# Chunk inverse from 16-row blocks, with the norm factor of the first groups applied after the projection

## The chip, the cores and the metric

The kernel runs on all 8 cores of one Trainium2 chip. Every core runs the same program on its own part of the sequence; no data goes between cores. The metric is the device time of the slowest core in microseconds. Before the change the median of three runs is 678.66 us (676.48 to 678.98).

## The reference, cut to what matters

One decoder layer for a prompt of 2048 tokens (and 8 single sample tokens): a mixer with a gated delta rule and a chunked gate, then an MLP. All in fp32.

```python
h = rmsnorm(x, norm_mix_g)                      # x * rsqrt(mean(x*x) + eps) * gain
p = h @ w_in                                    # q, k, v, gate, a, b, u, v columns
q, k, v = silu(causal_conv(p[q k v]))           # 4 taps; q and k are then l2-normalised
gc = cumsum(gdec) per chunk;  decay[i,j] = exp(gc[i] - gc[j]) for i >= j
A = I + strictly_lower((k*beta) @ k.T * decay)
T = inverse(A)                                  # unit lower triangular, per chunk and head
u, w = T @ (v*beta), T @ (k*beta*exp(gc))
# over the chunks in order:
v_new = u - w @ S;  o = (q @ S)*exp(gc) + (q @ k.T * decay) @ v_new
S = S*exp(g_last) + (k*exp(g_last - gc)).T @ v_new
x = x + [rmsnorm(o)*silu(gate), u*spatial(v)] @ w_o
y = rmsnorm(x + square(relu(rmsnorm(x) @ w_up)) @ w_down)
```

## The kernel before, in words

Each core handles its own 256 tokens for all outputs, but runs the state recurrence over all tokens up to them: 8 groups of 256 tokens (16 chunks of 128 rows; NG = 8, C = 2, H = 4 heads, Q = 8 chunk-head pairs in a group). In the slots 0 to 191 TensorE projects k and v of each group (8 tiles of 128 features a group); from slot 192 on it streams weights for its own tokens: 16 tiles of q, v, u and gate, 8 of w_o (from slot 240), 32 of w_up, 32 of w_down.

A main tile is three passes in fp32r: an operand is split into a high part (ScalarE, a copy to fp32r, L639) and a low part (VectorE, a subtraction, L899), and TensorE adds low x high, high x low and high x high over 8 slices of 128 (`three`, L1259, the matmuls of L1262 to L1264). A tile is 24 matmuls of 256 to 258 columns in three thirds; a third is one slot.

The order of work on every queue is written out: `ORDER` gives each step of each engine a slot, and `plan` (L301) sorts them among the thirds of the tiles. TensorE runs its list in order, so a step that waits holds all that stands behind it; so do ScalarE, VectorE, GpSimd (POOL) and the DMA queue of SyncE (SP). Data is handed over by semaphores.

The head: x of group 0 (xraw, features on partitions) and the same tokens with tokens on partitions (xtok) are loaded. ScalarE squares xtok (L652), VectorE makes the rms factor (L925, for later groups POOL at L572), puts it on a diagonal (L930), TensorE spreads it over all partitions (`spread`, L1296), VectorE multiplies x with it and with the gain (`xn`, L949), and then x is split (x_hi, x_lo). `project_ab` (L1309) projects the eight gate columns from the scaled x. ScalarE evacuates each tile twice (`evacuate`, L709): scaled with the first convolution tap into y, and unscaled into a line buffer from which VectorE adds the other three taps (L910).

The chunk inverse: VectorE scales k k.T with its decay into nm (`scale_pairs`, L994). The four diagonal 32 x 32 blocks of each chunk-head pair go through DRAM (n_dram) into blk, one block per partition: 32 blocks for a group, 64 partitions for the two groups of a batch (L488). VectorE inverts them there by rows (`eliminate`, L1003): for each of 30 columns one product and one addition. The result goes through DRAM (t_dram) back into t32 (L494 to L506), 32 rows on 32 partitions. join1 to join4 put the blocks together: VectorE transposes t32 into U (L1029), TensorE multiplies by the off-diagonal blocks, to 64 rows (join1, join2) and to 128 rows (join3, join4), with copies by ScalarE (L753 to L775) and VectorE (L1035, L1042). Batches are the groups (0,1), (2,3), (4,5), 6 and 7.

The chunks run in order over S: read_state (TensorE k S, VectorE R, L1044), solve (TensorE U R, ScalarE copy w, L792), update_state (TensorE, then VectorE S, L1054). turn_v and turn_k are transposes on TensorE that ScalarE scales out into av and kd.

Own tokens: own_consts (L507) loads constants and a broadcast of the decay rows into gb once chunk 11's state is made; POOL and ScalarE turn it into exponentials (`own_decay`, L606 and L830), which `scores` needs. gate_out and sample_out write the input of w_o.

The second and third norm: own_sum adds the residual, ScalarE squares each of 8 slices (L877, L894), TensorE sums each over the features with a matmul with ones (L1559), 16 in all. `final_scale` (L1248) makes the last rms factor by a bit trick and three Newton steps (L101 to L108) and `final` scales and stores 8 slices, one DMA each (L556).

## Time and profile before

| | us |
|---|---|
| median of the runs | 678.66 |
| profiled execution | 679.21 |
| its span on the slowest core | 677.5 |
| spans of the eight cores | 667.8 to 677.5 |
| TensorE matmul busy | 605.7 |
| VectorE busy | 513.8 |
| ScalarE busy | 416.4 |
| first main matmul starts at | 18.09 |
| last main matmul starts at | 658.54 |

Busy time is the union of an engine's instructions. Matmuls are pipelined and their ends are modelled, so the length of one is more than the step to the next. Idle time is given with what ended it. The granted clock is a share of 2.4 GHz; the two levels are 1.2 and 2.4 GHz. SPq is the DMA queue of SyncE.

### The profile page before, as it was taken

Reading aid. Unit: us, or ns where it says so; the run is one execution under the profiler, and the core shown is the slowest. Engines: PE = TensorE matmul, PEld = TensorE weight load, DVE = VectorE, ACT = ScalarE, POOL = GpSimd, SP = SyncE. Lnnn points to the kernel's source line nnn. Section 1 sums busy time; section 2 is a strip of 40 time slices with the busy share of each in tenths; the row PEclk is TensorE's granted clock in tenths of the full one; section 3 lists DMA queues with packets and bytes.
Section 4 is the critical chain, followed back from the end, with each engine's and each line's share of the span. In section 5 each row is a group of like instructions: output and inputs, shape, how many; then the busy total and the mean of one; then the engine's idle time right before and its main releaser. Section 6 shows DMA issues by size and latency. Waiting matters only on the chain.

```text
span 677.5 us, 16235 instructions; the slowest of 8 cores (667.8 to 677.5 us)
## 1 busy us (share of the span) xinstructions
PE 605.7 (89%) x6270; PEld 580.7 (86%) x6270; DVE 513.8 (76%) x1273; ACT 416.4 (61%) x1077; POOL 94.7 (14%) x295
## 2 busy tenths in 40 slices
PE   1999998899999998988898599879999999999990
PEld 0889998898998887988888499879999999999990
DVE  4888689978998799999999888766766766445434
ACT  3899968678599767767565553545555555333320
POOL 0226307231031600502000300000000000000000
PEclk9999998989999999987979799979999999999995
DMA  7933514422013330321244631437555555554514
GB/s 238 276 114 125 141 48 125 126 74 56 2 25 98 85 112 2 62 83 34 62 126 122 170 100 37 152 98 185 168 176 196 178 187 185 186 198 145 186 36 63
DMA packets 49258, 80.99 MB, mean 120 GB/s; under 512 B 22998, under 2 KB 32278, under 8 KB 49052
## 3 DMA queue, kind: packets, MB, share of 16 engines
q1 hardware_dynamic: 49180, 79.94, 39.6%
q8 instruction: 50, 0.82, 0.5%
q14 instruction: 28, 0.23, 0.1%
HBM read 76.18 MB, written 3.75 MB: 118 GB/s over the span
## 4 chain that ended last, share of the span: by engine, by line
PE 52%; DVE 21%; ACT 7%; DMA 6%; POOL 5%; issue 5%; SPq 2%; DVEq 0%; POOLq 0%; ACTq 0%
PE bank L1262 15%; PE bank L1263 14%; PE bank L1264 14%; PE bank L1271 4%; DVE blk L1017 4%; DVE part L1016 4%; DVE y L910 3%; DMA gb<-g_dram 2%; DVE w_cut L899 1%; PE bank L1276 1%; PE bank L1559 1%; DVE R L1051 1%; DMA blk<-n_dram 1%; DVE xraw L949 1%; ACT xtok L652 1%
## 5 line engine op out<-in xcount | busy, mean ns | idle before, releaser
L1262 PE MATMUL bank<-xc,w_kv 128*128 128x256 f32 (+1 forms) x512 | 154.1, 301 | 2.5 <-ACT line L732 1.6
L1263 PE MATMUL bank<-xc,w_kv 128*128 128x256 f32 (+1 forms) x512 | 146.2, 286 | 0.0
L1264 PE MATMUL bank<-xc,w_kv 128*128 128x256 f32 (+1 forms) x512 | 145.9, 285 | 0.0
L639 ACT ACTIVATE w_cut<-w_raw 128x1024 fp32r<-128x1024 f32 x88 | 92.7, 1059 | 73.4 <-PE bank L1264 63.7
L899 DVE TENSOR_TENSOR w_cut<-w_raw,w_cut 128x1024 fp32r<-128x1024 f32 x88 | 106.4, 1221 | 40.7 <-ACT w_cut L639 40.6
L1262 PEld LDWEIGHTS bank<-xc,w_kv 128*128 128x128 f32 x512 | 98.9, 193 | 7.9 <-ACT line L732 2.6
L1263 PEld LDWEIGHTS bank<-xc,w_kv 128*128 128x128 f32 x512 | 99.2, 194 | 0.0
L1264 PEld LDWEIGHTS bank<-xc,w_kv 128*128 128x128 f32 x512 | 98.9, 193 | 0.0
L910 DVE SCALAR_TENSOR_TENSOR y<-line,taps,y 128x256 f32<-128x256 f32 x192 | 80.1, 486 | 3.7 <-ACT line L732 3.3
L1262 PE MATMUL bank<-z,w_cut 128*128 128x258 f32 x256 | 73.0, 285 | 0.0
L1262 PE MATMUL bank<-h,w_cut 128*128 128x258 f32 x256 | 72.9, 285 | 0.0
L1263 PE MATMUL bank<-h,w_cut 128*128 128x258 f32 x256 | 72.3, 282 | 0.0
L1263 PE MATMUL bank<-z,w_cut 128*128 128x258 f32 x256 | 72.2, 282 | 0.0
L1264 PE MATMUL bank<-h,w_cut 128*128 128x258 f32 x256 | 72.2, 282 | 0.0
L1264 PE MATMUL bank<-z,w_cut 128*128 128x258 f32 x256 | 72.2, 282 | 0.0
L1016 DVE TENSOR_TENSOR part<-blk 64x30 f32<-64x30 f32 (+19 forms) x150 | 52.0, 347 | 4.4
L1017 DVE TENSOR_TENSOR blk<-blk,part 64x30 f32<-64x30 f32 (+19 forms) x150 | 51.1, 341 | 5.2
L1264 PEld LDWEIGHTS bank<-h,w_cut 128*128 128x128 f32 x256 | 48.6, 190 | 0.0
L1263 PEld LDWEIGHTS bank<-z,w_cut 128*128 128x128 f32 x256 | 48.5, 189 | 0.1
L1263 PEld LDWEIGHTS bank<-h,w_cut 128*128 128x128 f32 x256 | 48.5, 189 | 0.1
L1262 PEld LDWEIGHTS bank<-z,w_cut 128*128 128x128 f32 x256 | 48.4, 189 | 0.1
L1262 PEld LDWEIGHTS bank<-h,w_cut 128*128 128x128 f32 x256 | 48.2, 188 | 0.1
(293 smaller groups left out, 1379.9 us busy)
## 6 DMA issues: line engine op xcount, KB each, us to landing
w_raw<-in_w_up SPq DMA_DIRECT2D x32, 512.0 KB, 4.4
w_raw<-in_w_down SPq DMA_DIRECT2D x32, 512.0 KB, 3.7
xtok<-in_xt SPq DMA_DIRECT2D x16, 512.0 KB, 5.9
w_raw<-in_w_own SPq DMA_DIRECT2D x16, 512.0 KB, 4.9
xraw<-in_xg SPq DMA_DIRECT2D x7, 1024.0 KB, 7.9
gb<-g_dram SPq DMA_DIRECT2D x9, 512.0 KB, 4.1
y<-in_w_kv SPq DMA_DIRECT2D x8, 512.0 KB, 9.9
w_raw<-in_w_o SPq DMA_DIRECT2D x8, 512.0 KB, 5.2
```

Source lines behind the costliest of these rows:

```text
L639: return act.activation(to, src, ACT.Copy)
L652: act.activation(xtok[i % C][0:r, :], xtok[i % C][0:r, :], ACT.Square, accum_out=ss[0:r, i:i + 1]).then_inc(sem("squared"), 1)
L899: return dve.tensor_tensor(to, src, hi.bitcast(F32), ALU.subtract)
L910: ins = dve.scalar_tensor_tensor(out=out[i], in0=ln[:, i, j:j + GW], scalar=taps[:, t0 + i, j:j + 1], in1=out[i], op0=ALU.mult, op1=ALU.add)
L949: ins = dve.scalar_tensor_tensor(out=xraw[:, k, 0:wd], in0=xraw[:, k, 0:wd], scalar=gmix[:, k:k + 1], in1=b_misc[:, 0:wd], op0=ALU.mult, o ...
L1016: own_e.did(dve, dve.tensor_tensor(prod, col, row, ALU.mult))
L1017: own_e.did(dve, dve.tensor_tensor(below, below, prod, ALU.add))
L1051: ins = dve.scalar_tensor_tensor(out=by(R[:], H)[:, h, :], in0=by(b_state, H)[:, h, :], scalar=negg[:, n // C, q:q + 1], in1=by(av[:], H)[ ...
L1262: pe.matmul(out, wt[:, 1, k, :], xt(0, k), start=k == 0 and n == 0, stop=False, skip_group_check=True)
L1263: pe.matmul(out, wt[:, 0, k, :], xt(1, k), start=False, stop=False, skip_group_check=True)
L1264: last = pe.matmul(out, wt[:, 0, k, :], xt(0, k), start=False, stop=k == KT - 1, skip_group_check=True)
L1271: last = pe.matmul(by(bank, H)[:, h, :], lhsT(h), rhs(h), start=True, stop=True)
```

## The change

The blocks that VectorE inverts become 16 x 16 (NS): eight for each chunk-head pair, so that a batch of two groups fills 128 partitions, and the elimination has 14 columns instead of 30. One more level of joining, on TensorE, makes the 32-row blocks again: join_x multiplies the off-diagonal quarter by the transposed blocks, ScalarE copies the result (xs0), join_t multiplies it by the blocks, ScalarE copies that into t32. For join_x the blocks are also needed transposed: ScalarE makes a transposed copy of blk, which goes through DRAM (u_dram) into u16 beside t16. join1 to join4 stay.

For groups 0 and 1 (LATE) x is split with the gain alone; ScalarE keeps the spread factor (keep_scale), VectorE multiplies it in when it evacuates a tile, and ScalarE makes the tap product and the tail from that line. The gate columns get the gain in their weights and the factor at ab_tok. The first loads come in another order, x in four pieces ahead of xtok.

The squares of slices 0 to 6 are added on POOL (sq_part), and TensorE sums twice for each norm instead of eight times. The last rms factor is a square root on ScalarE, a reciprocal and one Newton step. y is stored in three pieces with the slices side by side. Sample steps share one semaphore. Nearly all slots of ORDER differ.

```diff
 ORDER, PE:
-        "join1": (86.01, 91.05, 128.01, 143.06, 175.01, 180.01, 197.02, 219.02),
+        "join1": (86.01, 95.01, 129.01, 145.01, 172.01, 182.61, 204.61, 221.03),
+        "join_x": (82.01, 91.01, 125.01, 137.52, 169.01, 180.51, 202.51, 217.01),
+        "join_t": (82.91, 91.91, 125.91, 138.42, 169.91, 181.41, 203.41, 217.91),
-        "spread": (-1, 15.01, 33.01, 48.03, 80.01, 97.01, 133.03, 148.03),
-        "project_ab": (-0.99, 20.01, 36.01, 57.01, 87.02, 104.01, 139.01, 159.02),
+        "spread": (3.01, 13.02, 35.01, 50.01, 80.01, 98.02, 134.01, 154.01),
+        "project_ab": (3.02, 20.01, 36.02, 56.01, 88.02, 111.01, 137.02, 160.02),
-        "solve": (90.02, 101.01, 117.02, 124.01, 137.01, 143.03, 166.01, 175.02, 185.02, 187.04, 197.03, 208.01, 215.02, 219.01, 229.01, 233.02),
-        "update_state": (91.02, 108.01, 119.02, 125.03, 137.03, 143.05, 166.04, 175.03, 185.03, 189.01, 204.01, 208.02, 215.03, 226.03, 229.02, 235.01),
+        "solve": (94.01, 98.04, 109.01, 117.01, 141.01, 144.01, 161.01, 167.01, 182.01, 191.01, 203.01, 207.02, 215.04, 218.04, 228.02, 233.01),
+        "update_state": (95.04, 98.05, 111.02, 122.02, 143.02, 146.02, 165.01, 172.02, 188.01, 197.01, 203.03, 210.01, 215.05, 221.01, 229.01, 239.02),
...
 ORDER, ACT:
-        "own_decay": (215.01,),
+        "own_decay": (216.01,),
+        "join_x": (82.41, 91.41, 125.41, 137.92, 169.41, 180.91, 202.91, 217.41),
+        "blocks_out": (60.51, 102.54, 149.52, 177.51, 207.51),
...
 ORDER, DVE:
-        "turn_out": (235.01, 239.03),
-        "gate_out": (239.04, 239.05),
+        "turn_out": (236.04, 239.02),
+        "gate_out": (239.01, 239.03),
...
 SP, blocks_out:
-                        sp.dma_start(t_dram[gs[0] // 2][rows_], blk[rows_].rearrange("p i j -> p (i j)")).then_inc(sem("t_out"), 16)
+                        for rows_, c, at in halves_of(b):
+                            sp.dma_start(small(t_dram, rows_, c), blk[at]).then_inc(sem("t_out"), 16)
+                            sp.dma_start(small(u_dram, rows_, c), blk_t[at]).then_inc(sem("t_out"), 16)
...
+                            for dram, to in ((t_dram, t16), (u_dram, u16)):
+                                frm = dram.rearrange("(s b q) (i j) -> s b i q j", b=NBLK, s=2, j=NB)
...
 SP, final:
-                        sp.dma_start(io["y"][d], x1[:, d, :]).then_inc(sem("stored"), 16)
+                    elif kind == "final" and a[0] + 1 in STORED:
...
+                        sp.dma_start(io["y"][:, begin:end, :], x1[:, begin:end, :]).then_inc(sem("stored"), 16)
...
 ScalarE:
+                    elif kind == "join_x":
...
+                        act.wait_ge(sem("join_pe"), 6 * g + 1)
+                        for at in range(0, P, NB):
+                            ins = act.activation(xs0[at:at + NS, :, NS:NB], by(b_join[at:at + NS, 0:Q * NS], Q), ACT.Copy)
+                        ins.then_inc(sem("join_act"), 1)
+                    elif kind == "join_t":
...
+                        act.activation(t32[:], by(b_join[:, Q * NS:Q * (NS + NB)], Q), ACT.Copy).then_inc(sem("join_act"), 1)
...
 VectorE, eliminate:
-                            r = NB - 1 - j
+                            r = NS - 1 - j
...
 VectorE, evacuate for g < LATE:
+                        dve.tensor_tensor(line[(f // 2) % 2][:, f % 2, HALO:], proj[u % 2][:, 0:GW], rs_wide[g], ALU.mult).then_inc(sem("line_made"), 1)
...
 VectorE, final_scale:
-                        rsqrt(dve, own_d, f_rs[:], f_ms[:], f_rt[:], True)
+                        dve.sem_inc(sem("ffn_scaled"), 1)
+                        dve.wait_ge(sem("sq_made"), 2 * KT + 1)
+                        did(dve.reciprocal(f_rs[:], f_rs[:]))
+                        newton(dve, own_d, f_rs[:], f_ms[:], f_rt[:])
...
 TensorE:
+                    elif kind == "join_x":
...
+                        for q in range(Q):
+                            for lo in (0, 2 * NB, NB, 3 * NB):
+                                at = slice(lo, lo + NB)
+                                last = pe.matmul(b_join[at, q * NS:(q + 1) * NS], nm[g % 3][at, q, at], u16[g % 2][at, q, NS:NB],
+                                                 start=True, stop=True, tile_position=(lo, lo))
...
+                    elif kind == "join_t":
...
+                        pe.wait_ge(sem("join_act"), 2 * g + 1)
+                        for q in range(Q):
+                            for lo in (0, 2 * NB, NB, 3 * NB):
+                                at = slice(lo, lo + NB)
+                                last = pe.matmul(b_join[at, Q * NS + q * NB:Q * NS + (q + 1) * NB], xs0[at, q, :], t16[g % 2][at, q, :],
+                                                 start=True, stop=True, tile_position=(lo, lo))
...
-                        pe.matmul(b_misc[:, 0:OW], ones[:], sq[d % 2][:], start=d == 0, stop=d == KT - 1, skip_group_check=True).then_inc(sem("sq_summed"), 1)
+                        pe.matmul(b_misc[:, 0:OW], ones[:], sq_part[:], start=True, stop=False, skip_group_check=True)
+                        pe.wait_ge(sem("sq_made"), KT * (1 + second))
+                        pe.matmul(b_misc[:, 0:OW], ones[:], sq[d % 2][:], start=False, stop=True, skip_group_check=True).then_inc(sem("sq_summed"), 1)
```

## Rows read from the trace of the kernel before

**Rows 1.** the page: its first line, and busy time by engine (us, share of span, instructions).

```profile
span 677.5 us, 16235 instructions; the slowest of 8 cores (667.8 to 677.5 us)
...
PE 605.7 (89%) x6270; PEld 580.7 (86%) x6270; DVE 513.8 (76%) x1273; ACT 416.4 (61%) x1077; POOL 94.7 (14%) x295
```

**Rows 2.** busy time by stretch: length, each engine, PE clock, DMA share, GB/s.

```profile
18.00:276.00 258.00, 243.25 (x2978) 228.86 (x2979) 221.66 (x610) 207.69 (x608) 77.55 (x249) 0.99 0.32 92
276.00:444.00 168.00, 142.64 (x1514) 135.44 (x1512) 150.50 (x443) 99.01 (x304) 16.01 (x39) 0.91 0.34 95
444.00:659.00 215.00, 214.73 (x1754) 214.01 (x1755) 124.78 (x177) 102.30 (x157) 0.00 (x0) 0.99 0.52 167
659.00:678.00 19.00, 1.91 (x8) 0.85 (x6) 8.55 (x21) 0.84 (x2) 0.00 (x0) 0.61 0.38 56
```

**Rows 3.** groups by line, TensorE, 18 to 444 us: busy, mean ns, idle before, releaser.

```profile
L1271 PE MATMUL bank<-w,kd 128*128 128x128 f32 x128 | 19.6, 301 | 7.5 <-ACT w L795 7.5
...
L1384 PE MATMUL bank<-U,nm 32*32 32x32 f32 x256 | 5.9, 198 | 3.8 <-DVE U L1029 3.8
...
L1405 PE MATMUL bank<-U,nm 64*64 64x64 f32 x128 | 5.5, 223 | 3.5 <-ACT t L770 3.5
```

**Rows 4.** the page: costliest groups, the elimination (columns as in rows 3).

```profile
L1016 DVE TENSOR_TENSOR part<-blk 64x30 f32<-64x30 f32 (+19 forms) x150 | 52.0, 347 | 4.4
L1017 DVE TENSOR_TENSOR blk<-blk,part 64x30 f32<-64x30 f32 (+19 forms) x150 | 51.1, 341 | 5.2
```

**Rows 5.** groups by line and shape, VectorE (columns as in rows 3).

```profile
L1224 DVE RECIPROCAL f_rs<-f_ms 128x258 f32<-128x258 f32 x1 | 1.8, 1766 | 0.0
...
L1016 DVE TENSOR_TENSOR part<-blk 64x58 f32<-64x58 f32 x6 | 1.3, 212 | 0.2
```

**Rows 6.** timeline, TensorE, 129 us: start, length, line, operation, tiles, count, [idle before].

```profile
129.61 0.28 PE L1264 MATMUL bank<-xc,w_kv 128*128 128x256 f32 x1
129.81 0.69 PE L1384 MATMUL bank<-U,nm 32*32 32x32 f32 x32
130.44 0.38 PE L1262 MATMUL bank<-xc,w_kv 128*128 128x256 f32 x1
```

**Rows 7.** timeline, TensorE, 131 to 134 us, before and behind the 48 records of join2.

```profile
131.48 0.28 PE L1264 MATMUL bank<-xc,w_kv 128*128 128x256 f32 x1
...
132.40 1.07 PE L1317 MATMUL bank<-xraw,ab_raw 128*32 128x256 f32 x16
```

**Rows 8.** timeline, ScalarE, 355 to 392 us (columns as in rows 6).

```profile
369.13 1.14 ACT L789 ACTIVATE kd<-bank,g_ekd 128x128 f32<-128x128 f32 x4 [1.88 <-PE bank L1276]
377.69 1.28 ACT L833 ACT_TABLE_LOAD   x1 [7.42 <-DMA gb<-g_dram]
```

**Rows 9.** DMA issues, whole run: count, KB each, median us from issue to landing.

```profile
t<-t_dram SPq DMA_DIRECT2D x32, 32.0 KB, 2.1
```

**Rows 10.** timeline, all engines, 0 to 24 us (columns as in rows 6).

```profile
7.18 1.04 ACT L652 ACTIVATE xtok<-xtok 128x1024 f32<-128x1024 f32 x1
...
12.54 3.22 DVE L949 SCALAR_TENSOR_TENSOR xraw<-xraw,gain_mix,bank 128x256 f32<-128x256 f32 x8 [1.43 <-PE bank L1304]
...
16.82 1.22 DVE L899 TENSOR_TENSOR w_kv<-y,w_kv 128x1024 fp32r<-128x1024 f32 x1
...
18.09 0.58 PE L1262 MATMUL bank<-xc,w_kv 128*128 128x256 f32 x1 [0.34 <-DVE w_kv L899]
```

**Rows 11.** DMA issues, 0 to 20 us (columns as in rows 9).

```profile
xraw<-in_xg SPq DMA_DIRECT2D x1, 1024.0 KB, 8.9
```

**Rows 12.** timeline, TensorE, 26 to 27 us (columns as in rows 6).

```profile
26.30 0.39 PE L1262 MATMUL bank<-xc,w_kv 128*128 128x256 f32 x1 [0.34 <-ACT line L732]
```

**Rows 13.** the chain that ended last: start, us, engine, tile, line, count.

```profile
455.97 0.87 PE bank L1559 x4
```

**Rows 14.** timeline, all engines, 655 to 680 us (columns as in rows 6).

```profile
661.10 0.43 DVE L1250 TENSOR_SCALAR f_ms<-bank 128x258 f32<-128x258 f32 x1 [1.25 <-PE bank L1559]
...
666.05 3.27 DVE L1254 SCALAR_TENSOR_TENSOR x<-x,gain_final,f_rs 128x258 f32<-128x258 f32 x8
```

More of the change, by code:

```diff
@@ L61 @@
 RAWS, CUTS = 4, 3
+STORED = (0, 3, 6, 8)
+OF_SAMPLE = {name: i + 1 for i, name in enumerate(("conv", "rows", "sq", "kq", "vb", "o", "oms", "dmask", "oa", "lo", "state"))}
 NKV = 2 * H
@@ L105, in rsqrt @@
         if fused:
[L106 to L108 removed]
+            newton(eng, own, r, m, tmp)
         else:
@@ new lines @@
+        "own_convolve": (207.03, 209.01),
+        "own_decay": (215.02,),
+        "mask_ws": (216.01,),
+        "scores": (218.02, 218.06),
+        "turn_b": (220.01, 227.01),
+        "sample_sums": (221.01,),
+        "mix_b": (226.01, 228.01),
+        "gate_b": (228.03, 228.04),
+        "sample_read": (229.01,),
+        "sample_delta": (230.01,),
+        "read_out": (233.02, 237.01),
+        "gate_b_lo": (236.02, 236.03),
+        "turn_out": (236.04, 239.02),
+        "gate_out": (239.01, 239.03),
@@ L229 @@
+        "squares": (7.01, 7.01, 25.01, 36.01, 64.02, 69.01, 121.01, 143.02),
+        "gate_end": (11.01, 30.01, 48.01, 66.01, 95.01, 123.01, 144.01, 169.01),
+        "decay_pairs": (30.02, 41.01, 67.01, 89.01, 124.01, 137.01, 156.01, 193.01),
+        "pair_scale": (33.01, 42.01, 72.01, 91.01, 117.01, 137.02, 164.01, 193.02),
+        "mask_ws": (211.01,),
         "own_decay": (215.01,),
+        "own_lo": (248.01, 248.01, 251.01, 256.01, 258.01, 259.01, 263.01, 263.01),
+        "down_square": (418.01, 418.01, 420.01, 420.02, 448.01, 449.01, 451.01, 451.01),
@@ new lines @@
+        "turn_q": (210.02, 215.03),
+        "mask_ws": (215.01,),
+        "scores": (216.01, 218.03),
+        "turn_b": (218.01, 221.02),
+        "sample_sums": (221.04,),
+        "mix_b": (221.05, 227.05),
+        "sample_rows": (224.02,),
+        "sample_read": (227.02,),
+        "read_out": (229.02, 236.01),
+        "sample_delta": (229.03,),
+        "turn_out": (235.01, 239.01),
+        "sample_out": (239.03,),
+        "own_lo": (267.01, 267.01, 267.01, 267.01, 267.01, 267.01, 267.01, 267.01),
@@ L275, in instances @@
         "squares", "diagonals", "spread", "project_ab", "turn_ab", "ab_tok", "gate_exp", "gate_end", "gate_sums", "sums_copy",
-        "decay_rows", "decay_pairs", "pair_exp", "key_squares", "key_sums", "pairs", "pair_scale", "scale_pairs", "join1", "join2", "join3",
+        "decay_rows", "decay_pairs", "pair_exp", "key_squares", "key_sums", "pairs", "pair_scale", "scale_pairs", "join_x", "join_t", "join1", "join2", "join3",
         "join4")}
```

521 lines of the change are left out of this document (307 added, 214 removed), and 15 rows, old and new, of the table ORDER.

## The prediction

> **What bounds the kernel now.** I read the page first, then busy time by stretch, then what TensorE waited for, then the timeline of the places that the change touches. The profiled execution took 679.2 us: the span of 677.5 us [rows 1] and 1.7 us around it. The runs shown have a median of 678.66 us, 0.5 us less.
>
> The reader is to see two things in rows 2. From 444 to 659 us TensorE is busy for 214.7 of 215 us: 72 weight tiles of three-pass matmuls, and nothing else matters there. From 18 to 444 us VectorE looks just as full (221.7 of 258 us, then 150.5 of 168), but TensorE is busy for 243.3 + 142.6 = 385.9 of 426 us as well. Its idle time there is 14.7 + 25.4 = 40.1 us. To this comes the clock: granted 0.91 from 276 to 444 us, so 2 x 0.09 x 168 = 30 us of that stretch at 1.2 GHz instead of 2.4. A lighter VectorE can give back only what TensorE lost to waiting and to the low clock, and the change adds work to TensorE. That is the core of the forecast.
>
> **Elimination.** Before: 5 batches x 30 steps x 2 instructions, 52.0 + 51.1 us of VectorE [rows 4]. After: 5 x 14 x 2 = 140 instructions of 14 to 56 elements over 64 or 128 partitions. The form of 58 elements takes 0.21 us [rows 5], so 140 x 0.21 = 29 us. VectorE loses 74 us of work (batches of one group are as short as those of two now). This is no term of the sum by itself; it makes VectorE's other results come earlier. Of TensorE's waits in 18 to 444 us those that a full VectorE explains are join1 for the transposes (3.8 us) and join3 behind VectorE's copy (3.5 us) [rows 3]. I take 6 of these 7.3 us as gone.
>
> **One more join level.** For each of the 8 groups TensorE gets join_x and join_t, 32 matmuls each; one fp32 matmul leaves two records, so 64 records each, on 32-row tiles. What such a block costs with everything around it is read between its neighbours: join1, 32 records, holds up the main matmuls from 129.61 to 130.44 us, 0.83 - 0.12 (the step between main matmuls, 215 us by 1754 [rows 2]) = 0.71 us [rows 6]; join2, 48 records, from 131.48 to 132.40 us, 0.80 us [rows 7]. That is 17 to 22 ns a record: 128 x 17 to 22 x 8 = 17 to 23 us. join_x moves 16 columns instead of 32 and both use four separate corners of the array as join2 does, so I take less than the lower end, 15 us. Bounds: 10 (half price for join_x) and 23.
>
> join_t waits for ScalarE's four copies of join_x. In five of eight groups (slots 82, 91, 169, 217, and 125 with only one other step between) no third of a tile stands between the two on TensorE's in-order queue, so everything behind, main tiles too, stands still. Four ScalarE pieces of 128 elements take 1.14 us [rows 8] and two hand-overs come to it: 1.3 us x 5 = 6.5 us when ScalarE is free. Bounds: 0 (something late before hides it) and 22 (ScalarE, busy for 60 to 80% [rows 2], is at something else for 3 us more each time). ScalarE also gets join_t's copy and the transposed copy of blk, some 12 us in 8 groups; it stays below VectorE and TensorE.
>
> The second set of blocks doubles what goes through DRAM, in 64-byte lines on the way to and from blk. The nearest row, a 32 KB piece in 128-byte lines, lands after 2.1 us [rows 9]. For the last group: 4 stores and 8 loads issued at about 0.5 us each and two landings, 6 + 4.2 = 10 us; it has from slot 208 to 217, nine thirds of about 2 us. Hidden; at three times the landing time, 18 us, it would just show.
>
> **Moved steps.** All queues have new slots; I price three moves. ScalarE's own_decay stood ahead of the copies of chunk 12 and held them for 7.4 us until the broadcast of gb landed [rows 8]; TensorE's update_state waited 7.5 us for ScalarE's w, most of it there [rows 3]. Now solve and turn_v stand ahead of it. Next late is scores, which needs the same exponentials: 6 us gained, not all. Solve and update_state stand back to back for seven chunks before and three after, about 0.7 us each while w is copied: 2 us. gate_out of the first own chunk now precedes turn_out of the second, on the chain that starts w_o: 2 us. With the 6 above TensorE gets back 16 of its 40 us. The low clock follows its waits: I take 6 us, from 12 of the 30 us. Sum from 18 to 444 us: +15 + 6.5 - 16 - 6 = about 0.
>
> **Head.** Today x is scaled before the split, so the first main matmul starts at 18.09 us, behind squares, the spread, eight products (3.2 us) and the subtractions [rows 10]. Now the raw x is split and the factor comes in at the evacuation. x lands 8.9 us after its issue at 2.2 [rows 11], as the last of 2 MB; in the new order it is the last of 1.5 MB: 2 + 0.75 x 9.1 = 8.8 us. Two split pieces on each side (about 0.8 + 0.8) and the weights' subtraction (1.2 [rows 10]) put the first matmul near 11.8 us, 6.3 us earlier. But only four thirds run: then TensorE's queue holds spread and project_ab, and xtok lands last of 3 MB, near 15.6 us. Today 5.4 us pass from the second square, when xtok is in, to the first use of the spread factor (7.18 to 12.54 us [rows 10]): 21.0 us. The kept copy and project_ab (1.5) and two thirds of tile 1 (1.9) follow, so tile 2 starts near 24.4 us, 1.9 us before the 26.30 of today [rows 12]. Bounds of the gain 0 and 6.3; I take 3. VectorE multiplies 16 evacuations instead of 16 xn of the same length: nothing.
>
> **Stream.** Each pair of squares matmuls costs 0.87 us [rows 13]. Of eight in own_lo two remain, and the four of down_square that stood inside the stream leave it: 10 x 0.435 = 4.4 us, in a stretch without idle time. The adds go to POOL, which has no other work there, one in about 3 us.
>
> **Tail.** From f_ms at 661.10 to the last scaling at 666.05 us lie 4.95 us [rows 14]; now f_ms, a root on ScalarE (0.5 with hand-overs), a reciprocal (1.8 [rows 5]) and three steps of 0.46: 4.2, so 0.7 less. From there to the end are 11.4 us, 3.3 of them scaling, the rest the landing of eight stores of 129 KB. Three stores with lines of 2 to 3 KB instead of 1 KB: I take 2 us less (bounds 0 and 4). Together 2.7.
>
> **Sum.** -3 + 0 - 4.4 - 2.7 = -10: 669 against 679.2, and 668.5 on the scale of the runs shown.
>
> **Rivals.**
> B, VectorE was the bound from 276 to 444 us. For: 150.5 of 168 us. Against: TensorE's 142.6. Then all 25.4 us of idle time there goes, the join stops are hidden, and 10 us come back from the clock: 15 - 25.4 - 10 = -20, with the other terms -30: 648. The Trainium skill, Trace Analysis, "Identifying the Most-Contended Engine", speaks for it: it takes the engine of highest occupancy as the one to relieve first and wants TensorE judged by weight-load time, not by matmul time. Weight loads are 135.4 us there [rows 2], 33 us below the stretch, so the headroom by that rule is larger than mine.
> C, the costs eat it: join as priced, 12 of the 16 us of waits regained and nothing from the clock: 15 + 6.5 - 12 = 9.5, less 10: 678.
> D, slower: join_t's stops. If ScalarE comes late, each of the five costs 4.5 us, and no clock is regained: 15 + 22.5 - 16 = 21.5, less 10: 690. It decides from about 2.2 us a stop. For: ScalarE's queue is in order and its table loads are 1.28 us each [rows 8]. Against: a lighter VectorE makes ScalarE's waits shorter.
> That late scaling doesn't save (TensorE stuck at spread) is the 0 of the head's bounds: 671.5.
>
> **Chances.** Forecast 0.42 (own range 660 to 675), B 0.27, C 0.17, D 0.14. About 0.5% (3.4 us) is what a measurement here can tell. Faster: 0.40 + 0.27 + 0.05 = 0.72; within: 0.02 + 0.10 = 0.12; slower: 0.02 + 0.14 = 0.16. The range 646 to 685 leaves out D and the lower edge of B.
>
> **What would show it.** Elimination near 29 us in VectorE's groups; join_x and join_t together about 1.9 us a group between main matmuls; TensorE's idle time from the first main matmul to w_o near 30 us, with stops of 1 to 2 us ahead of join_t; first main matmul near 12 and tile 2 near 24 us; four squares matmuls instead of sixteen; last scaling to end near 9 us. Wrong if that idle time falls under 15 us (B) or the stops before join_t exceed 2.2 us (D).

## The result and the profile after

The changed kernel takes 691.6 us (median of four runs, 687.8 to 698.6) against 678.8 us before (676.5 to 680.4). The forecast was 668.5 us, with a range of 646 to 685; the time went the other way. The profiled execution is the longest of the four (698.6 us), and in it cores 4 to 7 (one die) ran slower than the others, so the times and ratios that follow come from executions in which neither die did, and the main table also gives cores 0 to 3 alone. On that scale the changed kernel takes 689.9 us and 1.017 times as long as before (95% interval 1.011 to 1.023).

First the page's head and, by the same four stages as [rows 2], busy time by stretch on core 6, where the middle ends at 472.6 us (length, then each engine with its instructions, PE clock, DMA share, GB/s).

```profile
span 696.8 us, 18233 instructions; the slowest of 8 cores (681.2 to 696.8 us)
...
PE 616.1 (88%) x7270; PEld 588.7 (84%) x7270; DVE 444.0 (64%) x1119; ACT 432.0 (62%) x1110; POOL 110.6 (16%) x307
```

```profile
15.00:276.00 261.00, 237.55 (x3304) 222.58 (x3305) 180.65 (x533) 202.24 (x580) 74.72 (x240) 0.98 0.39 97
276.00:472.60 196.60, 166.87 (x2232) 155.54 (x2230) 124.69 (x388) 117.88 (x360) 22.44 (x47) 0.92 0.31 84
472.60:684.00 211.40, 210.31 (x1733) 210.00 (x1734) 126.14 (x175) 104.06 (x160) 12.23 (x12) 0.99 0.54 170
684.00:697.00 13.00, 1.25 (x5) 0.44 (x4) 7.60 (x15) 0.84 (x2) 0.00 (x0) 0.67 0.21 81
```

VectorE lost the 70 us that it was to lose (513.8 to 444.0), and the kernel got longer. The reader should see where: the end of the middle moved from 443 to 463 us on the mean of the cores, while stream and tail became shorter. A table worked out from the matmuls in the two traces shows it. The middle runs from the first main matmul to the first one of w_o; "idle" is the sum of the gaps in which no matmul runs, "occupied" is the rest. Means in us:

```
                       first main   middle = occupied + idle   stream   tail    end
before, eight cores       18.5      424.9 =   385.0  + 39.9    214.3   16.5   674.2
changed, eight cores      14.6      448.2 =   401.5  + 46.7    210.9   13.3   687.0
before, cores 0 to 3      18.5      426.0 =   385.6  + 40.4    214.2   15.9   674.6
changed, cores 0 to 3     14.3      444.9 =   400.5  + 44.4    211.1   13.7   684.0
```

On the eight cores head 3.9, stream 3.4 and tail 3.2 us were gained, and the middle lost 23.3: 16.5 in occupied time, 6.8 in idle time. On cores 0 to 3 the middle lost 18.9 (14.9 and 4.0). The granted clock hardly moved: over the middle it was 0.959 before and 0.964 in the changed kernel, which makes some 35 and 33 us at 1.2 GHz (twice the missing share, times the length; 36 and 30 us on cores 0 to 3). What TensorE waits for in the middle, by groups of its line list (core 6; busy, mean ns | idle before, releaser), answers to [rows 3]:

```profile
L1411 PE MATMUL bank<-w,kd 128*128 128x128 f32 x128 | 19.8, 302 | 11.2 <-ACT w L907 8.4 <-ACT kd L901 2.7
L1411 PE MATMUL bank<-state,y 128*128 128x128 f32 x128 | 19.3, 298 | 3.6 <-DVE state L1198 3.6
L1411 PE MATMUL bank<-R,U 128*128 128x128 f32 x128 | 18.0, 285 | 1.2 <-DVE R L1188 1.2
...
L1545 PE MATMUL bank<-t,xs 32*32 32x32 f32 x512 | 7.0, 210 | 12.6 <-ACT xs L859 12.5
...
L1516 PE MATMUL bank<-ones,nm 128*32 128x2 f32 x512 | 6.0, 176 | 4.7 <-ACT nm L837 4.7
L1535 PE MATMUL bank<-u,nm 32*32 32x16 f32 x512 | 5.8, 180 | 0.0
L1557 PE MATMUL bank<-U,nm 32*32 32x32 f32 x256 | 5.5, 192 | 1.0 <-DVE U L1166 1.0
...
L1578 PE MATMUL bank<-U,nm 64*64 64x64 f32 x128 | 5.5, 223 | 3.0 <-ACT t L882 3.0
```

The waits that VectorE ended for R and U are nearly gone (1.2 and 1.0, where the kernel before has 5.7 and 3.8); its wait for state grew to 3.6, from 0.3:

```profile
L1271 PE MATMUL bank<-R,U 128*128 128x128 f32 x128 | 18.9, 293 | 5.8 <-DVE R L1051 5.7
L1271 PE MATMUL bank<-state,y 128*128 128x128 f32 x128 | 17.9, 285 | 0.4 <-DVE state L1061 0.3
```

What is there now ends on ScalarE: w, xs, nm, t. L1545 is join_t, which waits for ScalarE's copy of join_x. Summed over all of TensorE's waits in the middle, and as means of the eight cores, those that VectorE ended fell from 12.7 to 6.7 us, those that POOL ended from 3.0 to 0.6, and those that ScalarE ended rose from 18.6 to 39.0 (on cores 0 to 3 from 18.4 to 36.8).

ScalarE itself was not much busier, but it stood. Its own waits in the middle for the new steps (line, what it waited for: us, times, longest), and the largest of VectorE's that a new step ends:

```profile
ACT xs L859 <- PE bank L1535: 10.2, 5, 5.5
...
ACT t L864 <- PE bank L1545: 9.1, 6, 4.5
...
ACT blk_t L849 <- DVEq L1156: 5.7, 4, 3.1
```

```profile
DVE U L1166 <- ACT t L864: 22.2, 7, 6.0
```

Three of the new steps make ScalarE stand for 25 us of the middle, and VectorE stands 22 us for one of them. What this does to TensorE can be followed at one place. ScalarE's and TensorE's timeline (start, length, line, operation, tiles, count, [idle before]):

```profile
171.59 0.38 ACT L815 ACTIVATE line<-bank 128x256 f32<-128x256 f32 x1
175.12 0.65 ACT L849 ACTIVATE blk_t<-blk 128x256 f32<-128x256 f32 x1 [3.15 <-DVEq L1156]
175.67 1.12 ACT L901 ACTIVATE kd<-bank,g_ekd 128x128 f32<-128x128 f32 x4
176.81 1.28 ACT L830 ACT_TABLE_LOAD   x1
178.11 1.06 ACT L830 ACTIVATE y<-y 128x1024 f32<-128x1024 f32 x1
179.07 1.04 ACT L699 ACTIVATE xc<-xraw 128x1024 fp32r<-128x1024 f32 x1
```

```profile
176.94 0.63 PE L1416 MATMUL bank<-ident,y 128*128 128x128 f32 x4 [1.11 <-ACT kd L901]
...
181.14 0.39 PE L1402 MATMUL bank<-xc,w_kv 128*128 128x256 f32 x1 [1.96 <-ACT line L815]
```

ScalarE waits 3.15 us for the last elimination piece, to make a copy of 0.65 us that TensorE needs only much later. Behind that copy stand kd, a silu with its table load, a split and an evacuation, and TensorE stops twice for these, 1.11 and 1.96 us: neither wait names blk_t. The Trainium skill, PSUM — Partial Sum Buffer, "Engine vs sequencer instructions", says that the queues of ScalarE, VectorE and GpSimd are strict FIFO; the 3.15 us, in which the kd copy and the rest did not overtake blk_t, agree with it. That TensorE would not have stopped without the copy is argued here, and tried below (blk_dve).

### The profile page after: what moved, and what is told of

Its sections match the earlier page's. It is cut to its first block, busy times and chain, and to the rows that moved or that the text cites. A ratio compares the mean times of both kernels' runs of the same rounds, so it can differ in the third digit from the quotient of the medians.

```text
span 696.8 us, 18233 instructions; the slowest of 8 cores (681.2 to 696.8 us)
## 1 busy us (share of the span) xinstructions
PE 616.1 (88%) x7270; PEld 588.7 (84%) x7270; DVE 444.0 (64%) x1119; ACT 432.0 (62%) x1110; POOL 110.6 (16%) x307
## 4 chain that ended last, share of the span: by engine, by line
PE 59%; DMA 10%; DVE 9%; ACT 9%; issue 5%; POOL 4%; SPq 3%; DVEq 0%; POOLq 0%; ACTq 0%
PE bank L1402 16%; PE bank L1403 15%; PE bank L1404 15%; PE bank L1411 6%; DMA gb<-g_dram 4%; DMA xtok<-in_xt 3%; PE bank L1416 1%; DMA w_raw<-in_w_up 1%; DVE blk L1154 1%; SPq L551 1%; DVE nm L1137 1%; DVE part L1153 1%; DMA blk<-n_dram 1%; DVE y L1024 1%; ACT xs L859 1%
## 5 line engine op out<-in xcount | busy, mean ns | idle before, releaser
L1402 PE MATMUL bank<-xc,w_kv 128*128 128x256 f32 (+1 forms) x512 | 155.5, 304 | 20.3 <-DVE w_kv L1013 14.9
L1013 DVE TENSOR_TENSOR w_cut<-w_raw,w_cut 128x1024 fp32r<-128x1024 f32 x88 | 108.3, 1243 | 43.2 <-ACT w_cut L699 43.0
L1402 PEld LDWEIGHTS bank<-xc,w_kv 128*128 128x128 f32 x512 | 99.6, 194 | 24.6 <-DVE w_kv L1013 14.9
L1403 PEld LDWEIGHTS bank<-z,w_cut 128*128 128x128 f32 x256 | 48.5, 189 | 0.0
L1402 PEld LDWEIGHTS bank<-z,w_cut 128*128 128x128 f32 x256 | 48.4, 189 | 0.0
L1404 PEld LDWEIGHTS bank<-z,w_cut 128*128 128x128 f32 x256 | 48.3, 189 | 0.0
L1198 DVE SCALAR_TENSOR_TENSOR state<-state,g_etot,bank 128x128 f32<-128x128 f32 x64 | 17.9, 343 | 38.1 <-PE bank L1411 37.8
```

What stands on the lines that cost most here:

```text
L1013: return dve.tensor_tensor(to, src, hi.bitcast(F32), ALU.subtract)
L1198: ins = dve.scalar_tensor_tensor(out=by(S[:], H)[:, h, :], in0=by(S[:], H)[:, h, :], scalar=etot[:, n // C, q:q + 1], in1=by(b_state, H)[: ...
L1402: pe.matmul(out, wt[:, 1, k, :], xt(0, k), start=k == 0 and n == 0, stop=False, skip_group_check=True)
L1403: pe.matmul(out, wt[:, 0, k, :], xt(1, k), start=False, stop=False, skip_group_check=True)
L1404: last = pe.matmul(out, wt[:, 0, k, :], xt(0, k), start=False, stop=k == KT - 1, skip_group_check=True)
```

## The experiments

### The short elimination alone, in the kernel before

```diff
+                            if j % 4 != 1:
+                                continue
                             own_e.did(dve, dve.tensor_tensor(prod, col, row, ALU.mult))
```

> The kernel before with 8 of the 30 elimination steps of each batch (left out: the other 22), so VectorE has some 75 us less and nothing is added anywhere. The prediction's step: 6 us less, 672.5. Rival B (VectorE was the bound from 276 to 444 us): 15 to 25 us less, 655 to 664. Rival M: under 3 us less.

667.9 us (one execution), where before took 679.5 in the same series: 11.6 less. On cores 0 to 3 of the profiled execution the middle is 413.6 us, where before has 426.0 on the same cores: 5.8 less idle and 6.5 less occupied. The occupied part goes with the clock: granted 0.975 in place of 0.957 over the middle of these cores, some 20 us at 1.2 GHz in place of 36. The expectation, which counted waits alone, had half of what came; with the prediction's 6 us for the clock, which it took from all the waits together, the sum is met. It is a third of the 35 us of rival B. One wait of TensorE did not go but changed its name: at the own chunks (slot 216) the cores of before wait some 6 us, on six of the eight ended by VectorE's R; now a wait of 6.1 to 9.0 us is there on every core, and ScalarE ends it (TensorE's waits, core 2):

```profile
PE bank L1273 <- ACT w L795: 11.6, 6, 8.6
```

### Head, stream and tail without the level

ORDER, the elimination, its DMAs and the joins are those of before from slot 46 on; all else is that of the changed kernel (the cut is against the changed kernel).

```diff
-NS = 16
-PIECES = (6, 6, 6, 6, 6)
+PIECES = (12, 24, 7, 14, 11)
-        "join_x": (82.01, 91.01, 125.01, 137.52, 169.01, 180.51, 202.51, 217.01),
-        "join_t": (82.91, 91.91, 125.91, 138.42, 169.91, 181.41, 203.41, 217.91),
```

> The head, the squares on POOL, the square root and the three stores of the changed kernel, with the 32-row elimination of the kernel before and its order from slot 46 on. Theory L (the extra join level costs TensorE some 16 us of matmuls and 9 us of stops, and the lighter VectorE gives back no more than 7): this keeps the gains of head, stream and tail without the level, 679 - 4 - 4 - 3 = 668 us, ratio to before 0.985. Rival O (the level is paid for, the new order of the head and the middle loses the time): 680 us or more, ratio 1.00 or above.

672.1 us (672.13 and 672.16) against 678.4 in the same series (678.10 and 678.70): 6.3 us less, 0.991. It is faster than both kernels. Its middle is 427.3, 2.4 more than before: it starts 3.6 us earlier and holds the spread and project_ab that stood in the head. On the mean of the cores the kernel ends 7.7 us earlier. Theory L, which said 668, is nearer than rival O (680 or more), with a little over half of the 11 us that it gave to head, stream and tail.

### Two of the moved steps alone, on top of that

```diff
 ACT:
-        "own_decay": (215.01,),
+        "own_decay": (215.035,),
 DVE:
-        "gate_out": (239.04, 239.05),
+        "gate_out": (239.025, 239.05),
```

> The first kernel of this study (32-row elimination, new head, stream and tail; 672.1 us) with two of the moved steps of the change alone: own_decay behind turn_v and solve on ScalarE, the first gate_out ahead of the second turn_out on VectorE. The prediction gave them 6 + 2 us: 664. Rival M (a wait taken away only moves to the next step of the same chain, as it did where ten steps of the changed kernel were re-slotted): 670 us or more.

672.9 us: nothing gained of the 8. The wait at slot 216 is still there (3.9 to 6.5 us by core), now ended by VectorE alone, and a new one of 2.4 us for ScalarE's y stands behind it on every core (waits of TensorE, core 4):

```profile
PE bank L1368 <- DVE R L1145: 8.5, 4, 6.4
```

With the line of the light elimination above, this settles that place: two things were late there by 6 us or more, VectorE's R behind the elimination pieces and ScalarE's w behind own_decay. The list names the one that came last. Taking away either one leaves the other.

### Matmuls of the level left out

```diff
-                        for q in range(Q):
+                        for q in range(Q if g == 0 else 1):
-                            for lo in (0, 2 * NB, NB, 3 * NB):
+                            for lo in (0, 2 * NB, NB, 3 * NB)[0 if g == 0 else 3:]:
```

> The changed kernel, but from the second group on join_x and join_t issue one matmul each instead of 32 (left out: the products of these two steps; all waits and copies stay). Theory L: 12.0 us of TensorE's occupation x 7/8 go at once, 10 us less, 681 us. Rival V (the middle goes at the pace of ScalarE and VectorE, TensorE's own work is hidden): under 4 us less.

682.4 us, against 689.9 for the changed kernel: 7.5 less, nearly all in occupied time (401.5 to 393.1 on the eight cores, 400.5 to 393.6 on cores 0 to 3). Theory L said 10.

### TensorE doesn't wait for the copy of join_x

```diff
-                        pe.wait_ge(sem("join_act"), 2 * g + 1)
-                                last = pe.matmul(b_join[...], xs0[at, q, :], t16[g % 2][at, q, :],
+                                last = pe.matmul(b_join[...], ident[at, at], t16[g % 2][at, q, :],
```

> The changed kernel, but join_t multiplies by a piece of the identity instead of join_x's copy, and the copy reads the identity too, so that TensorE goes from join_x to join_t without waiting (left out: the coupling of the two 16-row halves). Theory L: the stops ahead of join_t, 5.9 to 13.5 us a core, go, and the time falls by 6 to 10 us, to 681 to 685. Rival: the next wait, join1's for the same copies by way of VectorE, takes their place, and the time falls by less than 3 us.

ScalarE's copy reads the identity too, but is still made, and still waits for join_x. 690.2 us against 689.9: nothing. On cores 0 to 3 the middle is 440.7 us with 41.3 of idle time, against 444.9 with 44.4: the stops ahead of join_t, 7.3 us on these cores, are all gone, and other stops took more than half of their place, one of them of 2.9 us (for ScalarE's y, slot 219). So the stops that the forecast priced and that rival D rested on are not by themselves what makes the kernel slow: ScalarE still stands for its copy.

### Ten steps in other slots

```diff
 ACT:
-  pair_exp 5, 6: 137.03, 162.01   own_decay: 216.01   turn_k 15: 239.03   key_sums 2: 65.01
+  pair_exp 5, 6: 138.83, 164.03   own_decay: 217.45   turn_k 15: 234.02   key_sums 2: 68.01
 PE:
-  key_sums 2: 64.01   pairs 2: 66.01   update_state 10: 203.03   read_state 11: 203.04
+  key_sums 2: 67.01   pairs 2: 69.01   update_state 10: 204.02   read_state 11: 205.02
 DVE:
-  update_state 10: 203.05
+  update_state 10: 204.52
```

> The changed kernel with ten steps in other slots: on ScalarE two pair_exp and own_decay behind the copies of join_x and solve that they held, the last turn_k earlier; on TensorE key_sums and pairs of the third group and update_state of chunk 10 some thirds later. Theory Q (the new waits stem from what stands ahead in ScalarE's in-order queue): stops of 2 to 4 us at six places shrink to about 1, 8 to 12 us less, 680 to 683 us. Rival M (a wait only moves to the next step): less than 4 us.

690.0 us: nothing. All the stops that were aimed at shrank or went (at slots 65, 139, 166, 204, 218 and 240), and others came, at slots 68 to 70, 144, 204, 219 and 240. The idle time is 45.0 on cores 0 to 3, where the changed kernel has 44.4. Rival M stands: a step in an in-order queue can be moved, but what it waits for isn't sooner by that.

### The copies of join_x and join_t by VectorE

```diff
-                    elif kind == "join_x":     # ScalarE
-                            ins = act.activation(xs0[...], by(b_join[...], Q), ACT.Copy)
+                    elif kind == "join_x":     # VectorE
+                            ins = dve.tensor_copy(xs0[...], by(b_join[...], Q))
```

> The changed kernel with the copies of join_x and join_t made by VectorE instead of ScalarE (some 12 us of work moved). Theory S (ScalarE's load and queue make the middle slow): the two long stops ahead of join_t shrink to about 1 us and ScalarE's other results come earlier, 5 us less or more, 685. Rival M: the waits move on, under 3 us less.

692.3 us, 1.020 of before (1.0145 to 1.0252): nothing gained, though ScalarE was rid of 12 us of work and of both waits. VectorE now stands in its place (its waits, core 1):

```profile
DVE xs L1153 <- PE bank L1537: 14.5, 5, 6.7
```

For these two copies it isn't ScalarE's load, then: whoever makes them has to stand for them.

### The whole change in the order of before

ORDER is that of before from slot 46 on, with slots of their own for the elimination, the block copies, join_x, join_t and the joins next to them.

```diff
-        "join_x": (82.01, 91.01, 125.01, 137.52, 169.01, 180.51, 202.51, 217.01),
+        "join_x": (81.51, 89.51, 123.51, 137.005, 170.51, 179.6, 196.5, 216.51),
```

> The changed kernel, all of it (16-row elimination, join_x, join_t, new head, stream, tail), but from slot 46 on in the order of the kernel before; only the elimination, the block copies, join_x, join_t and the joins next to them have slots that fit them. The short elimination alone was worth 11 us in that order, the level costs 10.6 us of TensorE and 4 to 9 us of stops. Theory P (the new order of the middle loses the 12 us that the sum can't place): 672 - 11 + 10.6 + 4 to 9 = 676 to 681. Rival L2 (the level itself costs more than its matmuls and stops): 686 to 692, as the changed kernel.

697.0 us (one execution); the middle is 450 us on cores 0, 1, 4 and 5 of the profiled one and 451.5 on all eight. Theory P, which blamed the new order, falls: in the order of before the whole change is no faster. It is even above the 686 to 692 of rival L2; the runs don't show why it is slower than in the new order.

### Load back on VectorE

```diff
+                        for _ in range(12 if b < 4 else 0):     # dve_load: behind each elimination piece
+                        for _ in range(9):                      # dve_spread: behind each convolve step
+                            own_e.did(dve, dve.tensor_copy(part[:], ident[:, 0:NS * NS // 4]))
```

> The changed kernel with 288 short copies of 64 elements added behind the elimination pieces of its first four batches, some 70 us of work on VectorE as before the change. If the lighter VectorE gave 7 us or less back: 690 + 7 = 697 at the most. If it had given back 15 or more, and the new order ate it: 705 or more. If nothing: 690.

> The changed kernel with 288 short copies on VectorE again, but nine behind each of the 32 convolve steps instead of in five bursts: 56 us of copies and some 14 of hand-overs. If load as such slows the middle, as much as its relief gave in the order of before: 8 to 11 us more, 700. If the 55 us of the burst were its place in the queue and VectorE has room in the changed kernel: under 3 us more, 693. If load costs what it takes: 740.

747.0 and 719.7 us, 57 and 30 more than the changed kernel, for some 70 us of VectorE (56 to 58 us of copies and the hand-overs between them). The first is far above 705, the least that was expected if the lighter VectorE had given back 15 us or more and the new order had eaten it; the second lies between the times that were named. VectorE is busy for 64% of the changed kernel, but its free time isn't there for use: put into its queue behind the pieces of four batches, 57 of some 70 us come through to the end, and spread thinly 30. TensorE's idle time in the middle is 94.6 and 64.9 us, and the granted clock there 0.914 and 0.936 (46.7 us and 0.964 in the changed kernel). So the new order needs the time that the short elimination set free.

### Matmuls without hand-overs

ScalarE makes none of its three copies (blk_t, join_x, join_t), which leaves out the coupling of the two 16-row halves; blk itself is stored twice in place of its transposed copy, join_t multiplies by the identity, and what read t32 reads t16, with join1 waiting for the end of join_t instead.

```diff
-                        act.activation(t32[:], by(b_join[:, Q * NS:Q * (NS + NB)], Q), ACT.Copy).then_inc(sem("join_act"), 1)
...
-                        dve.wait_ge(sem("join_act"), 2 * g + 2)
...
-                            ins = dve.transpose(u[at, :, at], t32[at, :, :])
+                            ins = dve.transpose(u[at, :, at], t16[g % 2][at, :, :])
...
-                        pe.wait_ge(sem("join_act"), 2 * g + 1)
...
+                        pe.wait_ge(sem("join_pe"), 6 * g + 2)
```

> The changed kernel with all 64 matmuls of join_x and join_t a group, but without the hand-overs around them: ScalarE's copies of both steps and its transposed copy of blk are left out, join_t multiplies by the identity, and the steps behind read the loaded 16-row blocks (left out: the coupling of the halves). Theory H (the level costs its matmuls, 8 to 12 us, and about 25 us more because TensorE, ScalarE and VectorE stand for one another at the four new hand-overs a group): 690 - 15 to 25 = 665 to 675. Rival (the rest is not the hand-overs but the small-line DMAs of the blocks, which stay here): 685 or more.

670.8 us: 19.1 less than the changed kernel, with all 64 matmuls a group and all DMAs of the level in place. Theory H stands for this kernel, and the small-line DMAs are cleared. The middle falls to 425.6, 393.8 occupied and 31.8 idle; on cores 0 to 3 from 444.9 to 426.0, 12.7 in idle and 6.2 in occupied time, though TensorE has the same matmuls. The occupied part goes with the clock: granted 0.980 over the middle of the eight cores in place of 0.964, some 17 us at 1.2 GHz in place of 33, and half of that difference is what the occupied time lost (7.7 us on the eight cores). So a third of what the hand-overs cost came with a lower clock (busy time by stretch, core 2, columns as above; the changed kernel, then this one):

```profile
15.00:463.00 448.00, 401.20 (x5535) 375.65 (x5536) 305.30 (x919) 320.15 (x939) 95.80 (x287) 0.96 0.35 93
```

```profile
15.00:443.00 428.00, 394.39 (x5534) 369.72 (x5532) 305.51 (x918) 304.16 (x889) 97.05 (x287) 0.98 0.37 97
```

### Hand-overs without the level

```diff
+                        pe.matmul(b_join[...], ident[at, at], ident[at, lo:lo + 16], ...)   # one for 32
+                            ins = act.activation(xs0[...], by(b_join[...], Q), ACT.Copy)
+                        act.activation(t32_d[:], by(b_join[...], Q), ACT.Copy)
+                        dve.wait_ge(sem("hand_act"), 2 * g + 2)
```

> The first kernel of this study (32-row elimination; 672.1 us) with the hand-overs of the level and nothing else of it: per group one matmul for join_x and one for join_t (32 in the first group), ScalarE's two copies, and VectorE's join1 waiting for the second, all on scratch data. Theory H: 672 + 15 to 25 = 687 to 697. Rival (a hand-over costs its stop on TensorE alone, 8 x 1.3 us at the most): 672 to 682.

The slots of join1, join2 and one join4 next to them are moved to fit. 681.2 us, 9.1 more than the same kernel without them. This lies under what theory H said and in the rival's span. The rival's mechanism isn't what the trace shows, though: TensorE stands only 0.8 us ahead of join_t (mean of the eight cores), and the wait for VectorE's U, which stands for the second copy, grew from 3.5 to 6.2 us. Two hand-overs of the three are in this kernel, without the transposed copy, and the rest of the queue is another.

### Which hand-over

```diff
 blk_dve, VectorE behind its last piece:
+                            dve.tensor_copy(blk_t[at], blk[at].rearrange("p i j -> p j i"))
 keep_last: no blk_t; no copy of join_x (join_t multiplies by the identity); the copy of join_t stays
 no_hand: the kernel "matmuls without hand-overs" with one matmul for 32
```

> The changed kernel with the transposed copy of blk made by VectorE right behind its elimination instead of by ScalarE, which stood 5.8 us for it: one hand-over of five batches less. If the hand-overs cost by the time that an engine stands in them: 4 to 6 us less, 685. If it is the copies of join_x and join_t that cost: 690.

> The changed kernel without the transposed copy of blk and without the copy of join_x, all matmuls kept, and the copy of join_t kept, for which VectorE stood 22 us (left out: the coupling of the halves). If VectorE's standing for that copy is the dear one: 684 or more, most of the 20 us stay. If each of the three costs about its share: 677. If the first two were all: 671.

> The changed kernel with neither hand-overs nor, from the second group on, the matmuls of join_x and join_t but one each (left out: both products). If the two add up: 690 - 20 - 8 = 662, and the middle is 7 us shorter than before, which is what the lighter VectorE and the new order give back. If they overlap: 668 or more.

With these the time of the changed kernel can be walked down (medians in us; the middle's mean over eight cores):

```
                                                    time     step    middle (occupied + idle)
changed                                             689.9            448.2 (401.5 + 46.7)
  the same, cores 0 to 3                                             444.9 (400.5 + 44.4)
blk_t copied by VectorE instead of ScalarE          683.8    -6.1    437.2 (398.7 + 38.5)
no blk_t, no copy of join_x, TensorE not waiting    673.2   -10.6    426.7 (393.4 + 33.3)
no copy of join_t either                            670.8    -2.4    425.6 (393.8 + 31.8)
one matmul for 32                                   669.7    -1.1    424.3 (389.1 + 35.2)
hybrid, for comparison                              672.1            427.3 (387.2 + 40.1)
```

(The ratios to before are 1.010 for blk_dve, 0.992 for keep_last and 0.987 for no_hand.) The first step rests on three runs each (687.8 to 693.2 against 682.0 to 688.1) and on the middle, 437.0 against 444.9 us on cores 0 to 3; the second is clear of the noise; the last two lie within the spread of the runs (670.6 to 676.4 without blk_t and the copy of join_x, 667.3 to 673.0 in the last). blk_dve met its expectation: a copy that takes VectorE 1.9 us in all (five copies of 0.39) gives back some 6, since ScalarE no longer stands for VectorE:

```profile
L1152 DVE COPY blk_t<-blk 128x256 f32<-128x256 f32 (+1 forms) x5 | 1.9, 387 | 0.7
```

keep_last went against its first reading: the copy of join_t costs 2.4. But VectorE doesn't stand 22 us for it there any more; with the other two copies gone it stands 8.8 (VectorE's waits, core 3):

```profile
DVE U L1148 <- ACT t L846: 8.8, 7, 3.4
```

So the prices hold in this order of removal: the 10.6 of the second step are the copy of join_x, TensorE's stop for it, VectorE's copy of blk_t, and what they added to VectorE's wait. And the two savings, hand-overs and matmuls, don't add up: with the hand-overs gone the matmuls are worth about 1 us, not 7.5. They take 4.7 us less of TensorE, and 3.4 of it come back as idle time.

## Why the prediction was wrong, step by step

In short: ScalarE's three copies were taken as hidden but for TensorE's stops ahead of join_t, and cost 19 us of the kernel; two moved steps were counted as 8 us gained, and gave 0 when they were made alone; the clock was counted as 6, and gave 1 to 3.

- **Elimination, 29 us.** 28: 140 instructions of 0.20 us ([rows 4] had 103).

```profile
L1154 DVE TENSOR_TENSOR blk<-blk,part 128x14 f32<-128x14 f32 (+13 forms) x70 | 14.0, 200 | 2.4
...
L1153 DVE TENSOR_TENSOR part<-blk 128x14 f32<-128x14 f32 (+13 forms) x70 | 13.9, 198 | 2.3
```

- **Its worth, 6 of waits.** 5.8 idle when made alone, and 6.5 occupied besides. In the changed kernel too the waits that VectorE ends are some 6 us shorter; those that ScalarE ends took their place. Rival B gave it 25.4 of idle time and 10 of clock; the run measured 11.6 in all. The Trainium skill (Perfetto Trace Analysis, "Identifying the Most-Contended Engine"), which stood beside rival B, says to optimize the engine of highest occupancy first; here the engine that was fullest from 276 to 444 us was relieved of 75 us, and 11.6 came through.
- **join_x and join_t, 15 us of TensorE.** 12.0 us from step to step on core 6 (1.5 a group); all joins together went from 20.9 to 31.5 on the mean. Left out alone they gave 7.5 us. A little high.
- **The stops ahead of join_t, 6.5 us, at 1.3 each.** 5.8 to 6.6 on four of the cores, as forecast, and 11.2 to 13.4 on the other four. On core 6 three are 1.2 to 1.3, and two are 4.6 and 4.2, where something of ScalarE's that waits stands ahead of the copy. The second of them (ScalarE, then TensorE):

```profile
409.08 1.28 ACT L945 ACT_TABLE_LOAD   x1 [0.86 <-DMA gb<-g_dram]
412.32 1.06 ACT L945 ACTIVATE qkm<-qkm 128x1024 f32<-128x1024 f32 x1 [1.96 <-POOL qkm L659]
...
415.18 1.09 ACT L859 ACTIVATE xs<-bank 16x128 f32<-16x128 f32 x4
```

```profile
416.32 1.08 PE L1545 MATMUL bank<-t,xs 32*32 32x32 f32 x64 [4.23 <-ACT xs L859]
```

  This is own_decay again, one step further on. But by the run in which TensorE doesn't wait, all these stops together are worth nothing: rival D had the time of the result (690) by luck, with the wrong place.
- **ScalarE's copies, some 12 us, "below VectorE and TensorE".** This is the first step that failed. Their work was sized about right (the page has 432.0 us for 416.4), but what they cost is 6.1 + 10.6 + 2.4 = 19 us of the kernel, beyond TensorE's stops a term that the prediction put at nothing. The prediction named what stands behind TensorE's wait; it did not do so for the waits that the copies bring to ScalarE's own queue, 25 us of standing with evacuations, kd and w behind them.
- **Moved steps, 10 us of waits.** The second step that failed. Own_decay and gate_out gave 0 where 8 were taken. The waits of [rows 3] were counted as gone, each by the releaser that its row names; at slot 216 a second one was late by as much. And the row is that of core 4: there and on core 5 TensorE waited 4.5 and 5.1 us for w at that place, on the other six 0.7 to 1.4 behind 5.7 to 6.4 us for R. In the changed kernel, where R comes earlier as well, that stop is down to 0.7 us on every core, but own_decay then holds join_t (slot 218, 1.4 to 5.1 us). Ten more moves, made in the changed kernel, gave 0 as well. Solve and update_state, 2 us: on the mean of the cores the wait for w is 7.5 where it was 4.8.
- **The clock, 6 us, from 12 us less at 1.2 GHz.** The third step that failed. The time at 1.2 GHz fell by 2 us on the eight cores and by 7 on cores 0 to 3, so 1 to 3 us came. The clock was to follow TensorE's waits, and these became longer. Where they became shorter it did follow: 16 us less at 1.2 GHz with the short elimination alone, and 16 less without the hand-overs.
- **Blocks through DRAM, hidden.** Right as far as the runs show: with the DMAs in place and the hand-overs out, the kernel is at 670.8 (the stores start a little earlier there, without the copy that they waited for).
- **Head, 3 us, first matmul near 11.8 and tile 2 near 24.4.** On the mean the first main matmul came 3.9 us earlier, at 14.6, and tile 2 1.6 earlier, at 25.1 (26.7 before). x landed at 11.5 and not at 8.8, and the weights' subtraction stood behind x's on VectorE (ScalarE, VectorE, TensorE):

```profile
11.48 1.71 ACT L728 ACTIVATE xc<-xraw,gain_mix 128x256 fp32r<-128x256 f32 x4 [1.25 <-DMA xraw<-in_xg]
12.02 1.68 DVE L1070 SCALAR_TENSOR_TENSOR xc<-xraw,gain_mix,xc 128x256 fp32r<-128x256 f32 x4 [2.22 <-ACT xc L728]
...
13.62 1.22 DVE L1013 TENSOR_TENSOR w_kv<-y,w_kv 128x1024 fp32r<-128x1024 f32 x1
```

  The late factor itself works, and the queue of TensorE at spread gives most of it back, as forecast.
- **Stream, 4.4 us.** 3.4 on the mean, and about 4 on the cores that have no gap in it; four squares matmuls are left where [rows 13] showed pairs of 0.87 us.
- **Tail, 2.7 us.** 3.2 on the mean. The last scaling starts 4.16 us after f_ms, where 4.2 was worked out ([rows 14]: 4.95), and the end comes 6.25 us behind that, not 9: the stores land in 2.5 us, not the 5.4 of the kernel before (medians).

```profile
686.39 0.43 DVE L1387 TENSOR_SCALAR f_ms<-bank 128x258 f32<-128x258 f32 x1 [1.25 <-PE bank L1734]
...
690.55 3.27 DVE L1394 SCALAR_TENSOR_TENSOR x<-x,gain_final,f_rs 128x258 f32<-128x258 f32 x8
```

```profile
out_y<-x SPq DMA_DIRECT2D x2, 387.0 KB, 2.6
out_y<-x SPq DMA_DIRECT2D x1, 258.0 KB, 2.5
```

```profile
out_y<-x SPq DMA_DIRECT2D x8, 129.0 KB, 5.4
```

In the sum, then: head, stream and tail were 10.1 forecast and came to 10.5 on the means (7.7 in the kernel that has only them, for its middle takes 2.4 back, and 6.3 in its time). The middle was to come out at 0, with idle time near 30 us. It lost 19 us on cores 0 to 3 and 23 on all eight of the profiled execution, with 44 to 47 of idle time. The hand-overs are 19 of it, by the time as by the middle of cores 0 to 3 (444.9 to 426.0), and the matmuls 1 to 8, by whether the hand-overs are there. With both gone the middle is 424.3, as before's 424.9: the 12 us of the lighter VectorE don't show.

What stays open: without the level the changed kernel (669.7) is only 2.4 us below the one with the long elimination (672.1), although the short one gave 11.6 in the order of before. Some 3 us of it are joins: the first group's matmuls and one in 32 are still there (all joins take 23.7 us against 21.0). The load tests show that the new order needs VectorE's free time; where it spends it the runs don't show, and none of them has the long elimination in the new order.

## What to carry to other kernels

Price a new step by every queue that it enters, not by its own length alone: on an in-order engine all that stands behind it waits with it, and the wait shows up on TensorE under the names of the steps behind it. A copy made by the engine that made the data (1.9 us of work on VectorE) gave back some 6 us here, because another engine no longer stood for it. Idle time of TensorE came here with a lower clock and so cost twice: 12.7 us itself and 6.2 us in longer occupied time. And before a wait in a list is counted as gained, look for what is late second at that place; an experiment that takes away the named releaser alone tells in one run.

## What the runs showed that was not expected

The copy of join_t, for which VectorE stood 22 us, and still 8.8 when it was the last copy left, cost 2.4 us; the step of the walk that took out the copy of join_x, for which ScalarE stood 10, gave 10.6. The length of a wait in the list says little of its price. A VectorE that is busy for 64% of the time passed on 57 us of 70 added in bursts, and 30 when spread. With the same 5534 matmul records in the middle, TensorE was occupied for 8 us less (401.5 to 393.8) when it stood less. Two stores of 387 KB and one of 258 KB land in 2.6 and 2.5 us, where eight of 129 KB took 5.4.
